# The prelude of a two-block kernel: modulation product in four column groups, first projection by input quarters, another order of transfers, last rows late

## What was changed

The stationary matrix of the modulation product is widened to 32 columns of which two are filled. Feature block k writes to the 32 partitions of group k mod 4 of the PSUM bank, so that each group sums two blocks; the flip, now a matmul with a matrix of ones at four places (`quarter_sum`), also sums the four groups. The key projection goes quarter by quarter over all four tiles, with the next quarter's product after its second tile and the flip after its third. Context, constants and x are transferred ahead of the modulation weights. The gain and the norm's factor are multiplied in one step, and the remainder is taken straight from that. Of the 16 row transfers the last four come in the stream of later weights and are worked on much later.

```diff
-            for j in range(4):
+            def first_rows(j):
                 if j >= 2:
                     sp.wait_ge(ada_done, j - 1)
                 for half in range(2):
                     ...
+            small(ctxt[:], a["ctx"], ctx_in)
+            small(averages[:], a["averages"], ctx_in)
+            small(pv[:], a["pv"], ctx_in)
+            small(x[:], a["x"], x_in)
+            first_rows(0)
+            stream_unit("s0", 0, 0)
+            stream_unit("s0", 1, 1)
+            first_rows(1)
+            stream_unit("s0", 2, 2)
+            stream_unit("s0", 3, 3)
+            first_rows(2)
+            first_rows(3)
...
+                    slot_units(4, 8)
+                    small(wlr[:], a["w_lr"], small_in)
+                    small(csil[:], a["c"].partition_broadcast(P), small_in)
+                    small(gla_masks[:], a["gla_masks"], small_in)
                     ada_rows(0)
                     ada_rows(1)
...
# TensorE
-                    ins = mm(banks[6 + j % 2][0:2, :], c2[:, k], adab[j % 2][:, k], start=(k == 0), stop=(k == KD - 1))
+                    q_ = 32 * (k % 4)
+                    ins = mm(banks[6 + j % 2][q_:q_ + 32, :], c_wide[:, k], adab[j % 2][:, k], start=(k < 4), stop=(k >= 4))
...
-                    ins = nc.tensor.transpose(banks[2 + j % 2][:, 2 * i:2 * i + 2],
-                                              modrow[:, j % 2, i * P:(i + 1) * P], ident[0:2, 0:2])
+                    ins = mm(banks[6 + j % 2][:, 2 * i:2 * i + 2], modrow[:, j % 2, i * P:(i + 1) * P], quarter_sum,
+                             start=True, stop=True)
...
+            mean_square(RMS_CTX)
+            mod_rows(0, 3, lambda: mean_square(RMS_X))
             flip_rows(0)
-            mod_rows(2, 1, lambda: mean_square(RMS_X))
-            flip_rows(1)
-            mod_rows(3)
-            flip_rows(2)
-            for s, k0, k1_ in ((0, 0, 4), (1, 0, 4), (0, 4, 6), (1, 4, 6), (2, 0, 6), (3, 0, 6)):
-                ...
-            for s in range(4):
-                tile_blocks(s, 6, KD).then_inc(unit_used, 1)
+            fill(6)
+            for j in range(4):
+                for s in range(4):
+                    if j == 0:
+                        pe.wait_ge(lo_ready, s + 1)
+                        pe.wait_ge(banks_free, s + 1)
+                    ins = tile_blocks(s, 2 * j, 2 * j + 2)
+                    if j == 3:
+                        ins.then_inc(unit_used, 1)
+                    elif s == 1:
+                        mod_rows(j + 1)
+                    elif s == 2:
+                        flip_rows(j + 1)
# ScalarE
+            mod_rows(0)
+            round_unit(0, 0)
+            round_unit(1, 1)
+            modulated(0)
             mod_rows(1)
-            modulated(0)
-            round_unit(0, 0)
+            round_unit(2, 2)
+            round_unit(3, 3)
+            modulated(1)
             mod_rows(2)
-            round_unit(1, 1)
-            modulated(1)
-            round_unit(2, 2)
+            modulated(2)
             mod_rows(3)
-            round_unit(3, 3)
-            modulated(2)
             modulated(3)
# VectorE, for each quarter
+                for k in (2 * j, 2 * j + 1):
+                    v.scalar_tensor_tensor(xr[:, k], x[:, k], gain[:, 0, k:k + 1], r_x, ALU.mult, ALU.mult)
+                    v.scalar_tensor_tensor(ctxt[:, k], ctxt[:, k], gain[:, 1, k:k + 1], r_ctx, ALU.mult, ALU.mult) \
+                        .then_inc(full_ready, 1)
+                for k in (2 * j, 2 * j + 1):
+                    dve.wait_ge(split_hi, 8 * S_X + k + 1)
+                    ...
+                        ins = v.scalar_tensor_tensor(a_lo[:, k, tk], src[:, k], mod[:, jj, k:k + 1], a_hi[:, k, tk].bitcast(F32),
+                                                     ALU.add, ALU.subtract)
...
-            modulations(0, 9)
+            modulations(0, 4)
...
-            modulations(11, 15)
+            modulations(7, 10)
...
-            modulations(15, 16)
+            modulations(10, EARLY_ROWS)
...
+            modulations(12, 13)
...
+            modulations(13, 14)
...
+            modulations(14, 15)
...
+            modulations(15, 16)
```

More of the change, by code:

```diff
@@ L107, in bass_two_blocks @@
         over_d, over_dv, over_dh, ones = (averages[:, i] for i in range(4))
+        area_w = where[0]
         halves = sb("halves", [P, LOG2P - 1, P // 2])
+        c_wide = at("c_wide", [P, KD, 32], area_w)
         pairs_mask = sb("pairs_mask", [P, P], I32)
@@ L125, in bass_two_blocks @@
         mv = sb("mv", [P, 2, 4])
+        quarter_sum = stats[:, 0, 0, 0:2]
         area_x = where[0]
@@ L150, in bass_two_blocks @@
         adab = [at(f"adab{i}", [P, KD, 4 * P], arena + o_) for i, o_ in enumerate((69632, 36864))]
-        modrow = at("modrow", [2, 2, 4 * P], arena + 4096)
-        ADA_RING = [5, 6, 0, 1, 2, 3, 4, 5, 6, 0, 1, 4, 0, 1, 4, 1]
+        modrow = at("modrow", [P, 2, 4 * P], arena + 4096)
+        ADA_RING = [5, 6, 0, 1, 2, 3, 4, 0, 1, 0, 1, 0, 7, 7, 7, 7]
+        EARLY_ROWS = 12
         adaw = [at(f"adaw{i}", [P, 2, D], o_) for i, o_ in enumerate(
-            (area_h, area_s, arena + 69632, arena + 77824, arena + 36864, arena + 53248, arena + 61440))]
+            (area_h, area_s, arena + 69632, arena + 77824, arena + 36864, arena + 53248, arena + 61440, arena + 69632))]
+        csil_late = at("csil_late", [P, D], arena + 77824)
         sqx = at("sqx", [P, KD, N2], area_h)
@@ L289, in bass_two_blocks @@
         ada_in = sems("ada_in00 ada_in01"), sems("ada_in10 ada_in11")
-        row_in = sems("row_in0 row_in1 row_in2 row_in3 row_in4 row_in5 row_in6")
+        row_in = sems("row_in0 row_in1 row_in2 row_in3 row_in4 row_in5 row_in6 row_in7")
         block_used, block_hi, block_lo = sems("block_used block_hi block_lo")
         modrow_ready, mod_flipped = sems("modrow_ready mod_flipped")
-        ada_done, mod_taken, gain_ready, row_used, csil_ready = sems(
-            "ada_done mod_taken gain_ready row_used csil_ready")
-        full_ready, xr_ready = sems("full_ready xr_ready")
+        ada_done, mod_taken, row_used, csil_ready = sems(
+            "ada_done mod_taken row_used csil_ready")
+        (full_ready,) = sems("full_ready")
         act_seq, dve_seq = sems("act_seq dve_seq")
@@ L562, in group_blocks @@
                                 .then_inc(landed[j], 16)
-                    sp.wait_ge(std_ready, 2)
-                    sp.wait_ge(ada_done, 3)
+                    slot_units(4, 8)
+                    small(wlr[:], a["w_lr"], small_in)
+                    small(csil[:], a["c"].partition_broadcast(P), small_in)
+                    small(gla_masks[:], a["gla_masks"], small_in)
                     ada_rows(0)
                     ada_rows(1)
[L568 to L577, removed]
                     sp.wait_ge(cleared, 1)
@@ L582, in _ @@
                             small(w2[r0:r0 + RANK, d], a["gla_w2"][d], w2_in)
[L583 to L587, removed]
+                    slot_units(8, 9)
+                    sp.wait_ge(std_ready, 2)
+                    ada_rows(2)
+                    slot_units(9, 10)
+                    ada_rows(3)
+                    slot_units(10, 11)
+                    sp.wait_ge(ada_done, 3)
+                    ada_rows(4)
+                    slot_units(11, 12)
+                    ada_rows(5)
+                    sp.wait_ge(ada_done, 4)
+                    ada_rows(6)
+                    for p in range(7, 10):
                         ada_rows(p)
                     slot_units(12, 16)
-                    for p in range(12, 16):
+                    for p in range(10, EARLY_ROWS):
                         ada_rows(p)
@@ L601, in _ @@
                 pieces = [(first, n // 4, 0)]
+                if u0 == 0:
+                    pieces = [(i, i + 2, 0) for i in range(first, n // 4, 2)]
                 if "a_in" in parts:
                     pieces = [(0, 2, 8), (2, 4, -8), (4, n // 4, 0)]
-                for it0, it1, moved in pieces:
+                for at_, (it0, it1, moved) in enumerate(pieces):
+                    if u0 == 0 and at_ == 1:
+                        sp.wait_ge(sc_done, 4)
+                        sp.wait_ge(ks_ready, 2)
+                        sp.wait_ge(kt_done, 8)
+                        sp.dma_start(csil_late[:], a["c"].partition_broadcast(P)).then_inc(x_in, 16)
+                    if u0 == 0 and at_:
+                        ada_rows(EARLY_ROWS + at_ - 1)
                     if it0 < it1:
@@ L610, in _ @@
                                 stream_unit(name, it * 4 + (s + moved), s)
+                if u0 == 0:
+                    ada_rows(15)
                 u0 += n
@@ L974, in mod_rows @@
                     pe.wait_ge(modrow_ready, j - 1)
+                    pe.wait_ge(mod_taken, j - 1)
                 for k in range(KD):
@@ L985, in flip_rows @@
                 pe.wait_ge(modrow_ready, j + 1)
-                if j >= 2:
-                    pe.wait_ge(mod_taken, j - 1)
```

(85 more changed lines are left out.)

## The computation

```python
sh1x, sc1x, g1x, sh2x, sc2x, g2x = split(silu(c) @ w_ada + b_ada, 6)      # w_ada is 1024 x 6144
sh1c, sc1c, *_ = split(silu(c_ctx) @ w_ada + b_ada, 6)
hc = rms_norm(ctx, norm1_g) * (1 + sc1c) + sh1c
hx = rms_norm(x, norm1_g) * (1 + sc1x) + sh1x
k, v, lr = hc @ w_in[:, kv]             # context: keys, values, decay logits
u, vs, q, r, ga, gb, k, v, lr = split(hx @ w_in)
```

## Baseline

| what | value |
|---|---|
| time, median of three runs | 1301.78 us |
| span of the profiled execution | 1304.1 us |
| busy: TensorE, VectorE, ScalarE, GpSimd | 98%, 55%, 55%, 67% |
| DMA from 10 to 60 us | 400 to 423 GB/s, engines busy all the time |
| VectorE busy from 40 to 80 us; from 100 to 150 us | 38.5 of 40 us; 47.9 of 50 us |
| VectorE busy from 200 to 300 us | 25.3 of 100 us |
| granted TensorE clock from 0 to 400 us | 1.00 in every stretch |
| TensorE's waits from 150 to 600 us, all together | 5.0 us |

### Profiler output for the unedited kernel

How to read it: one execution, slowest core, us unless ns; L and a number is a source line. 1 busy time by engine, 2 the same in 40 slices (tenths; PEclk the granted TensorE clock), 3 DMA queues, 4 the chain that set the end, 5 groups by cost and what they waited for, 6 DMA issues and landing times.

```text
span 1304.1 us, 26944 instructions
## 1 busy us (share of the span) xinstructions
PE 1281.5 (98%) x9451; PEld 1189.5 (91%) x9451; DVE 722.1 (55%) x1668; ACT 714.2 (55%) x1290; POOL 878.8 (67%) x386
## 2 busy tenths in 40 slices
PE   9999999999999999999999999999999999999997
PEld 3688899999988898898899989999999999999986
DVE  3989852223587762467355346555633675555632
ACT  3656554554666664476232236666655556666653
POOL 0447956588778879654222217888798787888795
PEclk9999999999999999989998999999999999999999
DMA  9985264455556656633212214555556554655562
GB/s 369 404 321 190 82 216 157 129 162 183 178 152 199 189 158 201 182 105 107 66 51 64 66 33 146 184 183 178 173 162 189 179 183 154 195 180 185 159 190 77
DMA packets 66022, 217.75 MB, mean 167 GB/s; under 512 B 9896, under 2 KB 17320, under 8 KB 62608
## 3 DMA queue, kind: packets, MB, share of 16 engines
q1 hardware_dynamic: 65936, 216.56, 51.7%
HBM read 215.48 MB, written 1.05 MB: 166 GB/s over the span
## 4 chain that ended last, share of the span: by engine, by line
issue 40%; POOL 36%; PE 21%; ACT 1%; POOLq 1%; DVE 1%; ACTq 0%; DVEq 0%
POOL w_lo L627 35%; PE bank L735 9%; PE bank L1068 5%; PE bank L827 3%; PE bank L836 1%; PE bank L831 1%; POOL w_lo L634 1%; POOLq L624 0%; ACT h L1596 0%; POOLq L626 0%; ACT w_hi L1596 0%; PE bank L673 0%; PE bank L881 0%; PE bank L678 0%; PE bank L674 0%
## 5 line engine op out<-in xcount | busy, mean ns | idle before, releaser
L627 POOL TENSOR_TENSOR w_lo<-w_raw,w_hi 128x1024 fp32r<-128x1024 f32 x340 | 814.6, 2408 | 387.4 <-ACT w_hi L1596 386.4
L1596 ACT ACTIVATE w_hi<-w_raw 128x1024 fp32r<-128x1024 f32 (+1 forms) x372 | 378.0, 1020 | 126.4 <-PE bank L836 39.7
L735 PE MATMUL bank<-a_hi,w_hi 128*128 128x264 f32 (+3 forms) x704 | 200.5, 285 | 0.1
L735 PE MATMUL bank<-a_hi,w_lo 128*128 128x264 f32 (+3 forms) x704 | 200.2, 284 | 0.0
L735 PE MATMUL bank<-a_lo,w_hi 128*128 128x264 f32 (+3 forms) x704 | 199.9, 284 | 0.0
L712 PE MATMUL bank<-a_parts,w_hi 128*128 128x256 f32 x960 | 173.8, 284 | 0.2
L712 PEld LDWEIGHTS bank<-a_parts,w_hi 128*128 128x128 f32 x960 | 149.7, 192 | 1.1 <-ACTq L1853 0.5
L712 PE MATMUL bank<-a_parts,w_lo 128*128 128x256 f32 x480 | 135.8, 283 | 0.0
L735 PEld LDWEIGHTS bank<-a_hi,w_hi 128*128 128x128 f32 x704 | 132.9, 189 | 0.4 <-DVE a_lo L3482 0.3
L735 PEld LDWEIGHTS bank<-a_lo,w_hi 128*128 128x128 f32 x704 | 132.9, 189 | 0.1
L735 PEld LDWEIGHTS bank<-a_hi,w_lo 128*128 128x128 f32 x704 | 132.9, 189 | 0.0
(11 more groups left out here) (501 smaller groups left out, 2846.2 us busy)
## 6 DMA issues: line engine op xcount, KB each, us to landing
w_raw<-in_s SPq DMA_DIRECT2D x284, 512.0 KB, 3.6
w_raw<-in_down SPq DMA_DIRECT2D x48, 512.0 KB, 3.6
adaw<-in_w_ada SPq DMA_DIRECT2D x16, 1024.0 KB, 10.2
w_raw<-in_down SPq DMA_DIRECT2D x24, 384.0 KB, 3.2
adab<-in_w_ada_first SPq DMA_DIRECT2D x8, 1024.0 KB, 8.9
ctxt<-in_ctx SPq DMA_DIRECT2D x1, 1024.0 KB, 11.4
x<-in_x SPq DMA_DIRECT2D x1, 1024.0 KB, 15.4
out_h<-h SPq DMA_DIRECT2D x4, 256.0 KB, 2.6
```

The lines of the kernel that those rows point to most:

```text
L627: pool.tensor_tensor(w_lo[:, s], w_raw[:, s], w_hi[:, s].bitcast(F32), ALU.subtract) \
L735: ins = mm(banks[bank][:, tk], w_[:, s, k], x_[:, k, tk], start=(m == 0), stop=(m == 3 * KD - 1))
L1596: return nc.scalar.activation(out_, in_, f, **kw)
```

## Expected

TensorE was taken to set the pace until 62.8 us; with 21 us of products removed against later weights and loop waits, the key projection ends near 60 instead of 62.3, about 1.5 us gained: 1300.0 us, range 1292 to 1312.

## Timing with the edit

The kernel now needs 2.0% more time.

The changed kernel takes 1326.9 us (median of four runs, 1325.78 to 1328.28) against 1300.97 us for the kernel before beside it: a ratio of 1.0200, 95% interval 1.0186 to 1.0214, some 26 us slower. Its profiled execution spans 1326.4 us. The size of the loss is taken from the timed runs, its place from the landmarks of the profiles.

The account below looks back on a forecast made before the run.

Parts of the forecast that it names:

- the sum: Prelude up to the query projection: 21 us of products removed, against later weights, flips and waits; about 1.5 us gained.
- nearly gapless: Matmuls behind the query projection: its start carries to the end, and the rows moved late only unload VectorE.
- The clock: Prelude: the clock falls in TensorE's new gaps; named only within the strongest way to a slower result (slower 0.31).
- way to a slower result: Prelude: groups run one after another or the clock falls; key projection ends near 75, kernel about 1315 us; slower 0.31.
- the length of the loop: Key projection by quarters: 22.3 us of tiles, 5.4 of products, 1.2 of flips, 9 to 11 of waits, ending near 60.
- The first tile: Start of the key projection's tiles: 21.5 us, with the first quarter's modulation weights whole only at about 15 us.
- between the first flip and the first tile: From a flip to the first split, VectorE's small steps and new products and ScalarE's rounding: about 3.1 us.
- The flips: Flips of the modulation products in the key projection's loop: 1.2 us in its sum.
- The wait behind a flip: Key projection's loop: the tile behind the flip hides 1.4 us, so each of three quarters waits near 2 us.
- the key projection's weight units 2 and 3: Rounded only behind the second product, their remainders taking 1.0 + 2.4 us each: another 5 us of waiting.
- TensorE as the engine that paces the kernel: Until 62.8 us TensorE sets the pace; its modulation products run from 7.1 to 39.7 us, some 21 us removable.
- a quarter's product: Modulation product in the prelude: four column groups side by side, falling from 7.0 us to about 1.8.

## Afterwards

### Why the prediction was wrong

**The main cause was not in the sum.** The prediction said that the matmuls behind the query projection are nearly gapless, that its start therefore carries to the end, and that the rows moved late only unload VectorE. This step failed, and it made about half of the loss: 12.9 of 26.8 us in the profiled executions, and 15 of 26 in the timed runs. The new order of row transfers and the new list of buffers put the second four weight units of the value projection behind a row transfer whose buffer VectorE frees only after the decay logits. The units were requested at 110.7 us instead of 72.3, TensorE stood still for 10.6 us, and from the value projection to the first scores it took 70.0 us instead of 57.2. With only that request moved ahead of the row, these were 57.25 us again, and the kernel took 1311.8 us instead of 1326.9. "Nearly gapless before" says nothing about a transfer whose place in the queue changes.

**The clock was a rival only, and it came.** The sum put the clock at no cost; the prediction let it fall only in its way to a slower result. TensorE's gaps grew to 4 and 5 us, and the granted clock was 0.57 to 0.90 in the stretches from 10 to 50 us, where it had been 1.00. With the gaps filled by useless matmuls it was 1.00 again, and the kernel took 1323.9 us, 3 to 5 us less. The way to a slower result named 75 us for the end of the key projection, with products of 7.0 us, and the key projection did end at 75.0 us, but with products of 1.9 to 2.0 us in the loop: that this number fits is chance.

The Trainium skill, page "TensorE: Matmul & The Clock Gate", section "HAM oscillation — how this bites in real kernels", tells of a loop whose waits let the clock fall again at every turn; the trace agrees in part. The tiles behind the waits of 3.96 and 4.09 us soon ran at the lower level, those behind the wait of 1.91 us that ended at 56.93 us did not (0.62 us for a pair of records at 58.53), and those behind an equal wait that ended at 67.73 us did (1.05 us at 69.57).

**The start and the length of the loop.** The first tile was put at 21.5 us and came at 26.8 us; with the clock held at full it came at 24.5. Most of these 3.0 us at full clock lie between the first flip and the first tile, put at 3.1 us and measured as 5.5, of which 1.8 are VectorE held by GpSimd (last section). From the first tile on the prediction gave the loop 38 to 40 us; at full clock it took 42 (24.46 to 66.7). The flips were put at 0.4 us each, and took 0.95 at full clock. So the key projection ended at 66.7 us at full clock instead of the forecast 60, and at 75.0 as it ran. The wait behind a flip was forecast as near 2 us; it was 1.91 in two of the three quarters, and 0.64 in the one with slow tiles. That for the key projection's weight units 2 and 3 was forecast as 5 and measured as 4.1.

**TensorE did not set the pace.** The prediction began with TensorE as the engine that paces the kernel up to the query projection, and took 21 us of its products off. That premise failed too: with the column groups alone, in the old order, TensorE waited 8.0 us for the products' weights, the query projection started at 63.1 us as before (62.8), and the kernel took 1303.5 us against 1302.1.

**What was right.** The column groups run side by side: a quarter's product fell from 7.03 to 1.92 us, forecast as 1.8.

The Trainium skill, page "TensorEngine Tiling (Array Packing)", section "Tiling Modes", says that a 128x128 array can be used as four tiles of 128x32 that work in parallel; the trace agrees, with 16 records in 1.92 us where a single one took 0.44.

**What stays open.** With the request moved ahead, units 2 and 3 rounded earlier and the gaps filled, the kernel took 1308.6 us against 1302.0: some 6 of the 26 us are not traced to a cause. How much the earlier rounding is worth by itself is not shown either; alone it gave 1328.3 us, no gain on 1326.9.

### What to carry to other kernels

When a change reorders a queue of transfers, list for each transfer what has to be finished before it can be issued, not only its bytes: one request that waits for a buffer holds all those behind it, and the cost appears far from the edited stage. A faster product is worth nothing where its operands arrive at a fixed rate; look at what ends its waits first. And a loop of small steps over several engines, with the next product inside it, has to be costed with all its handovers: here a quarter with 5.6 us of tiles took 10.8 us at full clock.

### What the runs showed of the hardware that was not expected

A split of VectorE (the step that takes the remainder of the activations) was held by GpSimd. In the changed kernel this step has both inputs in SBUF, and the first one took 2.30 us while GpSimd worked on two weight units; the later ones, with GpSimd idle, took 0.47. VectorE's and GpSimd's timelines of the changed kernel:

```profile
23.32 0.47 DVE L2601 SCALAR_TENSOR_TENSOR ctxt<-ctxt,gain,bank 128x256 f32<-128x256 f32 x1
23.98 2.30 DVE L2607 SCALAR_TENSOR_TENSOR a_parts<-xr,mod,a_parts 128x256 fp32r<-128x256 f32 x1 [0.19 <-ACT a_parts L1613]
26.20 0.47 DVE L2607 SCALAR_TENSOR_TENSOR a_parts<-ctxt,mod,a_parts 128x256 fp32r<-128x256 f32 x1
```

```profile
21.33 4.66 POOL L645 TENSOR_TENSOR w_lo<-w_raw,w_hi 128x1024 fp32r<-128x1024 f32 x2 [20.46 <-ACT w_hi L1613]
```

The slow one ends at 26.28, 0.3 us after GpSimd's pair, and the first tile waits for it. The step just before, at 23.32, has one of its inputs in a PSUM bank and took 0.47 us inside the same pair. In the kernel before, the split too had one input in a PSUM bank, and with 512 columns it took 0.69 us inside a pair of GpSimd:

```profile
38.21 0.69 DVE L2517 TENSOR_TENSOR a_parts<-bank,a_parts 128x512 fp32r<-128x512 f32 x1
```

```profile
34.94 4.69 POOL L627 TENSOR_TENSOR w_lo<-w_raw,w_hi 128x1024 fp32r<-128x1024 f32 x2 [34.06 <-ACT w_hi L1596]
```

The Trainium skill, page "SBUF — State Buffer", section "Who interferes with whom", says that a VectorE instruction with two SBUF inputs contends with a GpSimd instruction that reads SBUF, and that one with at most one SBUF input, outside its two-port modes, does not; both traces agree. It cost the start of the tiles about 1.8 us (2.30 less 0.47), once. The late rows have both inputs in SBUF as well, and of two equal halves of a row the first took 1.21 us (from 237.97) and the second, begun after GpSimd had started a unit at 238.71, took 3.43 (from 239.11); there it cost nothing.

The clock also fell at different places in executions of the same instructions: up to the query projection the changed kernel and the one in which only the request of the four weight units stands earlier run the same instructions, and they reached it at 75.02 and 72.45 us, with a granted clock of 0.57 and 1.00 from 40 to 50 us.
